# A program of its own for the last pair of experts, with a re-split tail

**Profile.** One profiled execution on the slowest core, in us unless ns is written; L12 is line 12 of the kernel. 1 busy time (PEld: TensorE's weight loads), 2 busy tenths in 40 slices (PEclk: granted clock), 3 DMA queues, 4 the chain that ended last, 5 costly groups with the idle time before them and its releaser, 6 DMA issues.

```text
span 1305.2 us, 16045 instructions
## 1 busy us (share of the span) xinstructions
PE 1208.5 (93%) x6442; PEld 656.4 (50%) x6442; DVE 426.8 (33%) x794; ACT 288.8 (22%) x471; POOL 212.8 (16%) x97
## 2 busy tenths in 40 slices
PE   7999899999999999989899898989899898989895
PEld 7989789999833343333333333333333333333332
DVE  3553482365842231312212131312212131312215
ACT  3434443333322021120101021110101021110102
POOL 6665077665400000000000000000000000000000
PEclk9999999999999999999999999999999999999998
DMA  9553675645969999999999999999999999999992
GB/s 321 188 170 137 224 233 171 188 134 212 358 274 423 430 427 427 430 429 426 430 429 426 428 431 426 427 432 426 426 432 427 426 430 429 426 430 429 426 426 94
DMA packets 77275, 465.35 MB, mean 357 GB/s; under 512 B 5201, under 2 KB 43653, under 8 KB 52560
## 3 DMA queue, kind: packets, MB, share of 16 engines
q1 hardware_dynamic: 75936, 460.75, 86.4%
q0 software_dynamic: 1232, 4.07, 1.0%
q10 hardware_dynamic: 72, 0.03, 0.0%
HBM read 462.05 MB, written 2.90 MB: 356 GB/s over the span
## 4 chain that ended last, share of the span: by engine, by line
DMA 48%; PE 44%; DVE 3%; ACT 2%; issue 1%; POOL 1%; SPq 0%; DVEq 0%; ACTq 0%
DMA big<-in_w 48%; PE ps L1436 17%; PE ps L1807 14%; PE ps L1850 4%; PE ps L1418 3%; PE ps L1447 2%; PE ps L1523 1%; PE ps L1542 1%; POOL ring_lo L578 1%; ACT w_hi L662 0%; PE ps L1531 0%; PE ps L1826 0%; PE ps L1590 0%; PE ps L1472 0%; ACT Pp L737 0%
## 5 line engine op out<-in xcount | busy, mean ns | idle before, releaser
L1807 PE MATMUL ps<-big,xg 128*64 128x512 f32 x2048 | 469.6, 598 | 57.9 <-DMA big<-in_w 57.7
L1807 PEld LDWEIGHTS ps<-big,xg 128*64 128x64 f32 x2048 | 135.6, 136 | 354.0 <-issue 223.6
L578 POOL TENSOR_TENSOR ring_lo<-ring,w_hi 128x2048 fp32r<-128x2048 f32 x39 | 185.8, 4768 | 109.0 <-ACT w_hi L662 109.0
L630 POOL TENSOR_TENSOR yacc<-yacc,ln 128x512 f32<-128x512 f32 x1 | 1.6, 1579 | 941.4 <-ACT yacc L873 941.4
L841 ACT ACTIVATE gm<-gm 128x512 f32<-128x512 f32 x32 | 20.3, 634 | 532.3 <-DVE gm L1313 532.3
L1313 DVE TENSOR_SCALAR gm<-ps 128x512 f32<-128x512 f32 x32 | 22.1, 692 | 338.6 <-PE ps L1807 338.6
L1850 PE MATMUL ps<-big,actT 128*64 128x512 f32 x512 | 114.7, 601 | 0.0
L1269 DVE COPY ypair<-ps 64x512 f32<-64x512 f32 x32 | 22.2, 694 | 234.8 <-PE ps L1850 234.8
L662 ACT CAST w_hi<-ring 128x2048 fp32r<-128x2048 f32 x39 | 74.1, 1902 | 49.2 <-PE ps L1436 33.4
L1278 DVE TENSOR_TENSOR yacc<-ps,yacc 128x512 f32<-128x512 f32 x75 | 49.1, 687 | 104.1 <-PE ps L1418 104.1
L1850 PEld LDWEIGHTS ps<-big,actT 128*64 128x64 f32 x512 | 36.9, 138 | 69.8 <-issue 69.6
(11 more groups left out here) (311 smaller groups left out, 1247.0 us busy)
## 6 DMA issues: line engine op xcount, KB each, us to landing
big<-in_w SPq DMA_DIRECT2D x160, 2048.0 KB, 24.5
spare_b<-in_w SPq DMA_DIRECT2D x16, 2048.0 KB, 23.0
spare_a<-in_w SPq DMA_DIRECT2D x16, 2048.0 KB, 24.5
ring<-in_w_in SPq DMA_DIRECT2D x24, 1024.0 KB, 5.9
ring<-in_cache_mem_k SPq DMA_DIRECT2D x4, 1024.0 KB, 5.0
ring<-in_cache_mem_v SPq DMA_DIRECT2D x4, 1024.0 KB, 6.2
ring<-in_w_a_out SPq DMA_DIRECT2D x4, 1024.0 KB, 9.7
ring<-in_w_o SPq DMA_DIRECT2D x4, 1024.0 KB, 4.7
```

The costliest lines, as they stand in the source:

```text
L578: pool.tensor_tensor(ring_lo[:, SLOTS[key] % HR, :], slot(*key), w_hi[:, SPLITS.index(key) % 2, :].bitcast(F32), ALU.subtract)\
L1807: ins = pe.matmul(ps[CAP * hh:CAP * hh + CAP, b, :], xg[:, k, par, :], big[:, w1_big, SLOT * kk + 512 * p:SLOT * kk + 512 * p + 512], star ...
```

**Old kernel.**

| | before |
|---|---|
| median of 3 runs | 1309.01 us (1306.2 to 1309.28) |
| profiled execution, its own time | 1307.21 us |
| its span in the profile | 1305.2 us |
| TensorE busy | 1208.5 us, 93% |
| VectorE / ScalarE / GpSimd busy | 426.8 / 288.8 / 212.8 us |
| chain that ended last | DMA 48%, TensorE 44%, VectorE 3% |
| weight loads, 40 slices | 426 to 432 GB/s in the slices of the experts, 94 in the last |

**Computes.**

```python
def moe_ffn(x2d, w_r, b_r, w1, b1, w2, b2):      # 32 experts, top 4, D_MODEL = D_FF = 1024
    logits = (x2d @ w_r + b_r).astype(jnp.float32)
    top_v, top_e = lax.top_k(logits, TOP_K)
    gate = jax.nn.softmax(top_v, axis=-1).astype(x2d.dtype)
    ...
    def expert_block(args):
        xb, e = args
        h = xb @ w1[e] + b1[e]
        g = jnp.minimum(h[:, :D_FF], SWIGLU_LIMIT)
        lin = jnp.clip(h[:, D_FF:], -SWIGLU_LIMIT, SWIGLU_LIMIT)
        act = g * jax.nn.sigmoid(SWIGLU_ALPHA * g) * (lin + 1.0)
        return act @ w2[e] + b2[e]
    ...
    y = jnp.zeros((T + 1, D), x2d.dtype).at[slot_tok].add(out * slot_g[:, None])
    return y[:T]
...
y_p = layer_norm(DN_ALPHA * y_p + f_p, ln2_g[l], ln2_b[l])
y_s = layer_norm(DN_ALPHA * y_s + f_s, ln2_g[l], ln2_b[l])
```

**Change tried.** Pair 15 leaves the loop and has a program of its own on TensorE, VectorE and ScalarE; the loop runs pairs 1 to 14. In it TensorE does up of both experts (the second into banks 2 and 3 of PSUM, which held gathered rows), then down of both (the second into bank 3, from a second buffer for the turned activation); nothing is gathered for a further pair. SyncE starts the last three experts' w1 loads ahead of the last two experts' w2 loads. The number of passes is read before the last pair, no longer after it. In the tail VectorE still adds the five last parts to the totals in SBUF. It normalises three halves of 512 columns (it did four and a sample part), and ScalarE with GpSimd the sample part and the right half of the second 128 rows (they did the right half of the first). The sample part's statistics are kept on 128 rows.

```diff
         actT = at("actT", [P, 4, 2, CAP], rJ + 8192)
+        actT_last = at("actT_last", [P, 4, 2, CAP], rJ + 4096)
         rH = region(10240)
...
@@ -394,7 +395,8 @@
         GB, LB, XG, AT, YB, O0, ST = 0, 1, 2, 4, 5, 6, 7
         PAIRS = NE // 2
         LAST_PARTS = (4, 0, 1, 2, 3)
-        LAST_BANKS = (AT, ST, YB, XG, O0)
+        LAST_BANKS = (LB, O0, ST, XG, GB)
+        YL = XG + 1
         UP_PARTS = [(GB, 0), (GB, 1), (LB, 0), (LB, 1)]
 
...
@@ -486,11 +488,10 @@
                 for par in (1, 0):
                     up_weights(0, 2 * i + 2 - par, par)
                     down_weights(0, 2 * i + 3 - par, 1 - par)
-            up_weights(0, NE - 3, 1)
-            down_weights(0, NE - 2, 0)
+            for e in (NE - 3, NE - 2, NE - 1):
+                up_weights(0, e, e % 2)
             for e in (NE - 2, NE - 1):
-                up_weights(0, e, e % 2)
-            down_weights(0, NE - 1, 1)
+                down_weights(0, e, e % 2)
             sp.wait_ge(npass_ready, 1)
             passes = sp.value_load(npass[0:1, 0:1], min_val=1, max_val=PASSES)
             with sp.If(passes > 1):
@@ -508,14 +509,13 @@
                                  half.unsqueeze(0).broadcast_to([64, HALF])).then_inc(ln2_in, 16)
             for i, w in enumerate(("ln2_g", "ln2_b")):
                 sp.dma_start(ln2[:, i, :], rows(a[w])).then_inc(ln2_in, 16)
-            sp.wait_ge(y_left, 1)
+            sp.wait_ge(y_right, 1)
             for h in range(2):
                 sp.dma_start(o["y_s"][:, HALF * h:HALF * h + HALF], y2[64 * h:64 * h + 64, :]).then_inc(y_out, 16)
             sp.wait_ge(y_left, 2)
-            sp.wait_ge(y_right, 1)
             sp.dma_start(o["y_p"][0:P, :], yacc[:, 0, :]).then_inc(y_out, 16)
             for h in range(2):
-                sp.wait_ge(y_left, 3 + h)
+                sp.wait_ge((y_left, y_right)[h], (3, 2)[h])
                 sp.dma_start(o["y_p"][P:2 * P, HALF * h:HALF * h + HALF],
...
@@ -623,12 +623,11 @@
                 pool.dma_start(b1x[r * NE:(r + 1) * NE, :], a["b1"]).then_inc(b1_in, 16)
             lows(*SPLITS[at_b + 2:])
 
-            def right_half(nth, buf, tt, g, b):
-
-                r, c = slice(0, ROWS[tt]), slice(HALF, D)
+            def spread(nth, v, g, b):
+
                 pool.wait_ge(right_normal, nth)
-                link(pool.tensor_tensor(buf[r, tt, c], buf[r, tt, c], g[r, c], ALU.mult))
-                return pool.tensor_tensor(buf[r, tt, c], buf[r, tt, c], b[r, c], ALU.add)
+                link(pool.tensor_tensor(v, v, g, ALU.mult))
+                pool.tensor_tensor(v, v, b, ALU.add).then_inc(y_right, 1)
 
             pool.wait_ge(*full(*last_use("wo", 3)))
             pool.wait_ge(pad_ready, 1)
@@ -639,7 +638,8 @@
                 pool.tensor_tensor(x_lo[:, tt, :], x[:, tt, :], x_hi[:, tt, :].bitcast(F32), ALU.subtract)\
                     .then_inc(x_split, 1)
             pool.wait_ge(ln2_in, 96)
-            right_half(1, yacc, 0, ln2[:, 0, :], ln2[:, 1, :]).then_inc(y_right, 1)
+            spread(1, y2, g2s[:, :], b2ln[:, :])
+            spread(2, yacc[:, 1, HALF:D], ln2[:, 0, HALF:D], ln2[:, 1, HALF:D])
             pool.wait_ge(cv_out, 16)
             pool.wait_ge(mkv_out, 32)
...
+            def last_pair(n):
+
+                e = 2 * n
+                act.wait_ge(pickT_ready, n)
+                act.wait_ge(y_left_out, 2 * n)
+                act.wait_ge(y_right_out, 2 * n)
+                act.activation(y_hi[:, :], ypair[:, :], ACT.Copy, scale=gslot[:, 0:1]).then_inc(y_high, 1)
+                for par, to in enumerate((actT, actT_last)):
+                    act.wait_ge(gm_ready, e + par + 1)
+                    act.activation(gm[:, :], gm[:, :], ACT.Silu, scale=SW_ALPHA).then_inc(sg_ready, 1)
+                    act.wait_ge(act_turned, e + par + 1)
+                    act.activation(to[:, :, :, :], ps[:, AT, :].rearrange("p (c h s) -> p c h s", c=4, h=2),
+                                   ACT.Copy, scale=1.0 / SW_ALPHA).then_inc(actT_ready, 1)
+                for par, b in enumerate((YB, YL)):
+                    act.wait_ge(y_done, e + par + 1)
+                    act.copy(ypair[CAP * par:CAP * par + CAP, 0:512], ps[0:CAP, b, :]).then_inc(y_left_out, 1)
+
...
-            with act.If(passes > 1):
-                with act.Fori(1, passes) as q:
+            more = act.value_load(npass[0:1, 1:2], min_val=0, max_val=PASSES - 1)
+            with act.If(more > 0):
+                with act.Fori(0, more) as q:
+                    pair(q, PAIRS - 1)
                     for h in range(2):
-                        rows_gathered(q * (PAIRS + 1), h)
+                        rows_gathered(q * (PAIRS + 1) + PAIRS + 1, h)
                     for h in range(2):
-                        gathered(q * (PAIRS + 1), h)
-                    with act.Fori(0, PAIRS) as i:
-                        pair(q, i)
-            root(7, 2)
+                        gathered(q * (PAIRS + 1) + PAIRS + 1, h)
+                    with act.Fori(0, PAIRS - 1) as i:
+                        pair(q + 1, i)
+            last_pair(more * PAIRS + PAIRS - 1)
+            root(7, 2, P)
+            act.wait_ge(rstd_ready, 7)
+            act.activation(y2, y2, ACT.Identity, bias=shift[:, 2:3], scale=rstd[:, 2:3])\
+               .then_inc(right_normal, 1)
             root(8, 0)
-            act.wait_ge(rstd_ready, 7)
-            act.activation(yacc[:, 0, HALF:D], yacc[:, 0, HALF:D], ACT.Identity, bias=shift[:, 0:1],
-                           scale=rstd[:, 0:1]).then_inc(right_normal, 1)
             root(9, 1)
+            act.wait_ge(rstd_ready, 9)
+            act.activation(yacc[:, 1, HALF:D], yacc[:, 1, HALF:D], ACT.Identity, bias=shift[:, 1:2],
+                           scale=rstd[:, 1:2]).then_inc(right_normal, 1)
...
+            def last_pair(n):
+
+                e = 2 * n
+                gated_picks(PAIRS - 1)
+                lower_output(n)
+                for t in range(4):
+                    add_part(n - 1, t)
+                swiglu(e, GB, LB)
+                add_part(n - 1, 4)
+                dve.wait_ge(pickT_turned, n + 1)
+                dve.tensor_copy(pickTg[:, :], ps[:, ST, 0:T]).then_inc(pickTg_ready, 1)
+                swiglu(e + 1, XG, YL)
+                right_output(e, 0)
...
+            def last_stats(t):
+
+                dve.wait_ge(last_done, LAST_PARTS.index(t) + 1)
+                link(dve.tensor_tensor(total(t), ps[:, LAST_BANKS[t], :], total(t), ALU.add))
+                return dve.bn_stats(stats[:, t // 2, t % 2, :], total(t))
+
+            def left(tt, h):
+
+                v = total(2 * tt + h)
+                c = slice(HALF * h, HALF * h + HALF)
+                link(dve.scalar_tensor_tensor(out=v, in0=v, scalar=mv[:, tt, 0:1], in1=ln2[:, 0, c],
+                                              op0=ALU.subtract, op1=ALU.mult))
+                dve.scalar_tensor_tensor(out=v, in0=v, scalar=rstd[:, tt:tt + 1], in1=ln2[:, 1, c],
+                                         op0=ALU.mult, op1=ALU.add).then_inc(y_left, 1)
+
+            link(last_stats(4))
+            dve.tensor_copy(stats[0:64, 2, 1, :], stats[64:P, 2, 0, :])
+            link(dve.tensor_copy(stats[64:P, 2, 1, :], stats[0:64, 2, 0, :]))
+            moments(2, 2, 7, P)
+            last_stats(0)
+            inverse(2, 7, P)
+            link(last_stats(1))
+            moments(0, 2, 8)
+            last_stats(2)
             inverse(0, 8)
+            link(last_stats(3))
+            moments(1, 2, 9)
             dve.wait_ge(ln2_in, 96)
-            link(dve.scalar_tensor_tensor(out=y2, in0=y2, scalar=mv[:, 2, 0:1], in1=g2s[:, :],
-                                          op0=ALU.subtract, op1=ALU.mult))
-            dve.scalar_tensor_tensor(out=y2, in0=y2, scalar=rstd[:, 2:3], in1=b2ln[:, :],
-                                     op0=ALU.mult, op1=ALU.add).then_inc(y_left, 1)
-            spread_stats(1)
-            left(0)
+            left(0, 0)
             inverse(1, 9)
-            left(1)
...
+            def up_chunk(e, par, k, parts=UP_PARTS):
+
+                w1_big, kk = EXPERT_BIGS[k // 2], k % 2
+                if kk == 0:
+                    pe.wait_ge(big_full[w1_big], 16 * (e + 1))
+                for p, (b, hh) in enumerate(parts):
+                    ins = pe.matmul(ps[CAP * hh:CAP * hh + CAP, b, :], xg[:, k, par, :],
+                                    big[:, w1_big, SLOT * kk + 512 * p:SLOT * kk + 512 * p + 512],
+                                    start=False, stop=(k == KD - 1))
+                if kk == 1:
+                    ins.then_inc(slot_free if k < KD - 1 else up_done, 1)
+
+            def down_bias(par, out=YB):
+
+                for dh in range(2):
+                    pe.matmul(ps[CAP * dh:CAP * dh + CAP, out, :], sel[:, par, :],
+                              b2s[:, 512 * dh:512 * dh + 512], start=True, stop=False)
+
+            def down_half(n, par, j, turned=actT, out=YB):
+
```

(206 more changed lines are left out.)

27 lines of the change are left out of this document (12 added, 15 removed).

**Forecast.** The weight stream was taken as bound up to the last pair, then TensorE, then VectorE's tail. Terms: -3.9 - 0.9 - 0.3 = -5.1 us, 1303.9 us; predicted 1304.0 us, range 1300.5 to 1308.5.

**Outcome.** Change in run time: +0.43%.

| | before | after |
|---|---|---|
| median | 1308.01 us (1305.4 to 1309.97, 12 runs) | 1313.25 us (1310.03 to 1317.68, 12 runs) |
| ratio to before | | 1.0043, 95% interval 1.0033 to 1.0053 |
| span in the profile | 1305.2 us | 1310.5 us |

A forecast was written before the change was run, and what follows sets the result against it.

The forecast's parts named there:

- Reading the number of passes and branching ahead of the last pair: Ahead of the last pair on TensorE: moving the read of the passes there costs +1.0 us, with -0.9 after the outputs.
- The stream was to run dry near 1235: Weight stream: the next w1 load waits for TensorE to leave a buffer; 3 to 4 us allowed, last w2 landing near 1276.5.
- The strongest way to slower: Last expert's w1 loads start into an empty queue, in step with TensorE; time about 1313 us; chance of slower 0.08.
- lone trips of 10 us: Within the slower case: each w1 load of the last expert takes 10 us, where 2 MB at 430 GB/s take 4.9.
- The end of the stream: Before the change, the weight stream was said to end near 1272.6.
- TensorE was taken for the bound from 1235.8 on: Last pair: TensorE waits for a load until 1235.77, then is the bound; its down work ends about 1280.5, not 1284.9.
- 3.9 us of its saving: End of the last down product: taken as 1281 from a range of 1280 to 1281, so -3.9 us.
- The tail: After the last down product: less norm work on VectorE, more on ScalarE and GpSimd; -0.3 us net.
- two passes of 0.75 us saved: Tail: VectorE has one norm of a half less, two passes of 0.75 us.
- an end about 1 us behind VectorE: Tail: the right half of the last rows, through ScalarE and two GpSimd passes, ends about 1 us after VectorE.
- The 0.9 us behind the outputs: Ahead of the last parts' adds: -0.9 us, as the passes are read before the pair.

**Why the prediction was wrong.**

The measured outcome is +0.43% (1.0033 to 1.0053) where 0.4% less was forecast. Its main cause is that TensorE's branch over the programs for further passes was moved from the end, where the weight stream is over, to the front of the last pair, where the stream is full and feeds on TensorE. There the branch took 6.72 us (3.85 before), TensorE stood for 3.84 us and then ran at half clock, and with the new order of loads no weights moved meanwhile: two loads in a row landed 13.4 us apart instead of 4.9. Moved alone, in a kernel otherwise unchanged, the branch made it 0.35% slower (1.0022 to 1.0048). With one wait as the body, so that the branch is near and takes 0.21 us, and all else as changed, the ratio fell from 1.0043 to 1.0014 (1.0001 to 1.0027).

- **Reading the number of passes and branching ahead of the last pair was put at +1.0 us.** This step failed, and it decided the sign. It priced the read and branch at the 0.96 us that the chain showed at the end. That was only what stuck out from under queued matmuls; the branch itself had taken 3.85 us, and under a full stream it took 6.2 to 6.7 us in all three runs with the far body ahead of the last pair. What the front paid was a 3.84 us stop and 2.7 us of half clock (24 matmuls in 8.04 us against 5.30).
- **The stream was to run dry near 1235, at a cost of 3 to 4 us.** That it would run dry, and when, was right; the size was not. The last load landed 11.2 us later than before. With the stop taken away it was still 8.4 us later (0.8 us of it a later stream from the start), because a load started into an empty queue took 7.6 us alone, the next two, each started only when TensorE left a buffer, landed 6.1 and 7.6 us behind their forerunners instead of 4.9, and the last load of all 6.9 us behind its own.
- **The strongest way to slower had the last load landing near 1286, down ending near 1290 and the time at 1313 us, at a chance of 0.08.** Measured were 1286.08, 1289.78 and 1313.25. That it hit is luck in good part: it knew no stop, and took lone trips of 10 us for each w1 load of the last expert, a length that no run shows. One load went alone, in 7.6 us, and with the stop taken away the last load landed at 1283.25.
- **The end of the stream was misread by 2 us.** The fall of the rate near 1272.6 was taken for the last landing. The last load, started at 1250.15 with 24.7 us to landing, landed at 1274.85.
- **TensorE was taken for the bound from 1235.8 on, or as good as level with the stream, so that 3.9 us of its saving would come off the end.** This failed too, and it is where the forecast gain went. The saving itself was sized about right: in the run with the near branch TensorE waited 5.6 us for four loads of the last pair, and without these waits its down work would have ended near 1281.4 (an estimate: 1286.96 less 5.6), against 1280.5 forecast and 1284.87 before. But the stream withheld it. With near branch and old order of loads together there is neither stop nor dry stream, and the kernel is no faster than before (1.0002, 0.9990 to 1.0013). There TensorE waits for the last w1 load, from whose landing 18.5 us of work remain: 1.3 us to gain at most, and the new tail costs about as much. The slack that TensorE had against the stream was smaller than the saving.
- **The tail was put at -0.3 us.** It was a loss: with the new tail alone the ratio was 1.0011 (1.0002 to 1.0021). The forecast's own terms, two passes of 0.75 us saved and an end about 1 us behind VectorE, add up to -0.5. That GpSimd's passes take up to 1.64 us was about right (1.58); that VectorE's passes of 0.75 us would keep that length beside them was not: they took 1.75 and 1.64, and VectorE ended last, not GpSimd. From the last pass to the end it is 0.7 us more, with both stores of the last rows starting behind that pass; this was not tested by itself.
- **The 0.9 us behind the outputs** did go (2.81 to 1.98 us from the last down product to the first add).

What remains open is how the loss divides. In the changed kernel the near branch alone brings the ratio from 1.0043 to 1.0014, the old order of loads alone to 1.0012, both to 1.0002. Either takes out about 0.3 of the 0.43%, so inside the changed kernel neither is shown to be the larger, and their shares don't add. By the chains, the stop costs most where TensorE has no waits for loads that it could take the place of, or where loads wait for TensorE. That the branch also costs by itself is shown in the kernel before (0.35%); the new order of loads was not run there without the rest.

Why the far branch takes so long is shown in part. The Trainium skill, "Runtime: NRT & Kernel Launch", Instruction fetch mechanics, says that each engine streams its instructions in blocks through a queue of its own and that a taken branch to a target outside of what is held must fetch that block first. The traces agree with it. Between 1222 and 1240 us the instruction queue q8 moved two packets of 16 KB in each of the three kernels with the far branch there, and none in the other five; where the far branch stands at the end, it moved two between 1282 and 1288. The first of the two came 3.6 to 4.1 us after the branch had started under the full weight stream and 0.9 to 1.4 us after it with the stream over, and from that packet to the branch's end it was 2.4 to 2.6 us in all five. So nearly all of the difference between 3.4 to 3.8 and 6.2 to 6.7 us lies ahead of the first packet. That fetch and weights compete for the DMA engines fits this and was not isolated: the branches at the end pass over one pair program, those ahead of the last pair over two, and no run has a body of two with the stream over, or of one under it.

**What to carry to other kernels.**

Before moving a data-dependent branch, look up the branch itself on the sequencer, not the gap that it leaves in the chain: queued work may hide most of it where it stands and nothing where it goes. When an engine saves work beside a saturated stream, work out the end from each of the last landings (landing plus all that can only follow it); the smallest slack over these is all there is to gain, and a load order that makes the stream wait for that engine can turn a gain into a loss. Two engines sharing a tail want their heavy passes apart in time.

**What the runs showed of the hardware.**

- A branch on TensorE's sequencer took 0.21 us over a body of one wait, 3.4 to 3.8 us over one pair program with the weight stream over, and 6.2 to 6.7 us over two pair programs with the stream still moving 410 to 442 GB/s when the branch started. The first instruction packet came 0.9 to 1.4 us after the branch's start without the stream and 3.6 to 4.1 us with it. The same conditional on ScalarE and VectorE took 0.05 and 0.06 us in the changed kernel; their whole programs are shorter (462 and 787 instructions against TensorE's 6418).
- Loads of 2 MB land 4.9 us apart from a full queue. From an empty one a load took 7.6 us. The last load of the stream landed 5.9 to 6.9 us behind its forerunner in five of eight kernels; in four of the five the loads of the norm's factors were under way beside it, in the fifth its bytes were through 2 us ahead of its landing.
- After a stop of 3.3 to 3.8 us TensorE's granted clock was 0.50 (1.2 GHz); with the last pair started at once (near branch) it stayed at 1.00. Shorter stops had no fixed outcome: behind a wait of 3.12 us it stayed at 1.00 in one run, behind one of 2.37 us it fell to 0.50 in another.
- VectorE's two-input passes of 128x512 took 0.75 us alone and 1.63 to 1.75 us fully beside GpSimd's two-input passes, which themselves took 1.6 us instead of 1.26. The Trainium skill, "GPSIMD Engine Reference", Specifications, names this contention for VectorE instructions with two SBUF inputs; the traces agree, with the exception that a VectorE pass started just ahead of GpSimd's kept its 0.75 us.
